# A hybrid retention and mLSTM layer on 8 cores: output projection beside the last head, layer norm by blocks, n stored at the end

### What is the reference?

```python
def hybrid_layer(x, p, S_ret, C, n, m, pos0, ...):
    proj = jnp.einsum('btd,de->bte', x, w_in).astype(F32)      # 4 retention heads, 4 mLSTM heads of 256
    ...
    ret_o, S_new = retention(rq, rk, rv, S_ret)                 # chunks of 128 tokens
    ret_o = head_norm(ret_o, ret_gn_w) * jax.nn.silu(rg)
    h, C_new, n_new, m_new = mlstm(mq, mk, mv, ig, lf, C, n, m)
    m_o = head_norm(h, mlstm_gn_w) * jax.nn.sigmoid(mo)
    mix = jnp.einsum('bte,ed->btd', jnp.concatenate([ret_o, m_o], axis=-1), w_out)
    x1 = layer_norm(DEEPNORM_ALPHA * x + mix, ln1_g, ln1_b)
    ff = jnp.einsum('btf,fd->btd', jnp.square(jax.nn.relu(jnp.einsum('btd,df->btf', x1, w_ff1))), w_ff2)
    pe = jnp.einsum('btp,pd->btd', p, w_pe) * jax.nn.sigmoid(jnp.einsum('btd,de->bte', x1, w_pe_gate))
    x2 = layer_norm(DEEPNORM_ALPHA * x1 + ff + pe, ln2_g, ln2_b)
    return x2, S_new, C_new, n_new, m_new
```

### What does the change do?

Ten of the 16 output tiles (NEARLY) are multiplied over the first 14 of 16 contraction tiles (heads 0 to 6) in the last stage, one (tile, block) at a step between the chunk's steps, and added to ALPHA times the residual. What is left of them (two contraction tiles, from a separate buffer WREM) follows in FRONT. The residual is loaded one tile at a time, the first ten by GpSimd's queue from the end of stage 7 on; memory is laid out so that these loads wait for no store. FRONT goes by token blocks, with the sums as list entries of their own. Half of the gate weights have own buffers in the place of MIXT. The last chunk's n column goes to NPB, and n is stored once at the end. SINIT is indexed from the other end, and LNGB is loaded at the start.

```diff
-RING_TILES = ([("out", i) for i in range(16)] + [("pg", i) for i in range(16)] + [("w1", i) for i in range(8)]
+RING_TILES = ([("out", i) for i in range(16)] + [("pg", i) for i in range(8)] + [("w1", i) for i in range(8)]
...
+NEARLY = 10
...
     AR.off = markA
+    X1A = AR.alloc([128, 8, TOK], F32)
     RING = [AR.alloc([128, 16, 128], BF16) for _ in range(NRING)]
-    X1 = AR.alloc([128, 16, TOK], F32)
+    X1B = AR.alloc([128, 8, TOK], F32)
...
+    WREM = AR.alloc([128, NEARLY, 256], BF16)
...
+    EARLY = [(dt, bi) for dt in range(4) for bi in range(2)] + [(dt, 2) for dt in range(4)] + [(dt, bi) for dt in range(4, NEARLY) for bi in range(3)]
+    def early_at(c, p):
+        n = 4 * c + p - 2
+        return EARLY[n:n + 1] if n >= 0 else []
...
+        def project_early(dt, bi):
+            t0, nn = FMB[bi]
+            W = ring("out", dt)
+            for c in ((0, 1, 2), (3, 4, 5), (6, 7, 8))[bi]:
+                e.wait_ge(*PB.emptied("ytr", 6, c))
+            b, n = PU.take("early", dt, bi)
+            e.wait_ge(PU.free[b], n)
+            for kt in range(14):
+                ins = e.matmul(PU.t[b][:, 0:nn], W[:, kt, :], MIXT[:, kt, t0:t0 + nn], start=(kt == 0), stop=(kt == 13))
+            ins.then_inc(PU.full[b], 1)
...
+                if st == 8:
+                    for dt, bi in early_at(c, 0):
+                        project_early(dt, bi)
...
+        def project_rest(dt, bi):
+            t0, nn = FMB[bi]
+            e.wait_ge(*wrem_in("wrem"))
+            b, n = PF.take("out", dt, bi)
+            e.wait_ge(PF.free[b], n)
+            for j in range(2):
+                ins = e.matmul(PF.t[b][:, 0:nn], WREM[:, dt, j * 128:(j + 1) * 128], MIXT[:, 14 + j, t0:t0 + nn], start=(j == 0), stop=(j == 1))
+            ins.then_inc(PF.full[b], 1)
...
+    SUM_ORDER = {1: (0, 1, 10, 2, 11, 3, 12, 4, 13, 5, 14, 6, 7, 8, 9, 15), 2: tuple(range(16))}
+    FRONT = []
+    def mix(first, second):
+        done = 0
+        for n, w in enumerate(first):
+            FRONT.append(w)
+            upto = len(second) * (n + 1) // len(first)
+            FRONT.extend(second[done:upto])
+            done = upto
...
+    OUT_ORDER = (10, 0, 11, 1, 12, 2, 13, 3, 14, 4, 15, 5, 6, 7, 8, 9)
+    mix(of_block("out", 0), of_block("sum", 0))
+    later = of_block("out", 1, OUT_ORDER) + of_block("out", 2, OUT_ORDER)
+    FRONT += later[:6]
+    FRONT.append(("stat", 0, 0))
+    mix(later[6:24], norms(0))
+    mix(later[24:] + of_block("pg", 0, range(8)), of_block("sum", 1))
+    FRONT.append(("stat", 0, 1))
+    mix(of_block("pg", 0, range(8, 16)), norms(1))
+    mix(of_block("pg", 1, range(8)), of_block("sum", 2))
+    FRONT.append(("stat", 0, 2))
+    mix(of_block("pg", 1, range(8, 16)), norms(2))
+    FRONT += of_block("pg", 2, range(16))
...
+            new = SF[nxt][:, :, 256] if c < 7 else NPB[:, h, :]
+            e.scalar_tensor_tensor(new, old[:, :, 256], SD[:, c, h:h + 1], r[:, 256:258], ALU.mult, ALU.add).then_inc(PA.release("rows", hh, c), 1)
...
+        def residual(dt, bi, full, ps, release):
+            t0, nn = FMB[bi]
+            e.wait_ge(*x1_in[dt]("x1", dt))
+            e.wait_ge(*full)
+            e.scalar_tensor_tensor(x1(dt, bi), x1(dt, bi), ALPHA, ps[:, 0:nn], ALU.mult, ALU.add).then_inc(release, 1)
...
+            if kind == "out" and i < NEARLY:
+                e.wait_ge(*PU.emptied("early", i, bi))
                 e.wait_ge(*PF.filled("out", i, bi))
-                e.scalar_tensor_tensor(x1(i, bi), x1(i, bi), ALPHA, PF.tile("out", i, bi)[:, 0:nn], ALU.mult, ALU.add).then_inc(PF.release("out", i, bi), 1)
+                e.tensor_tensor(x1(i, bi), x1(i, bi), PF.tile("out", i, bi)[:, 0:nn], ALU.add).then_inc(PF.release("out", i, bi), 1)
+            elif kind == "out":
+                residual(i, bi, PF.filled("out", i, bi), PF.tile("out", i, bi), PF.release("out", i, bi))
+            elif kind == "sum":
+                add_square(1, i, bi)
...
-                if st == 8 and 0 < c < 5:
-                    load_ring(2 * c - 2)
-                    load_ring(2 * c - 1)
+                if st == 7 and c == 0:
+                    e.dma_start(out=WREM[:], in_=w_out[0:NEARLY, :, 1792:2048].rearrange("d p c -> p d c")).then_inc(wrem_in.done("wrem"), 16)
+                if st == 7 and c in (3, 4, 6, 7):
+                    e.wait_ge(*PU.filled("own", 7, {3: 8, 4: 14, 6: 20, 7: 29}[c]))
+                    if c == 7:
+                        load_x1(0)
+                        load_x1(1)
+                    for i in {3: (0, 1), 4: (2, 3), 6: (4, 5), 7: (6, 7)}[c]:
+                        load_ring(i)
+                if st == 8:
+                    for dt in (2, 3) if c == 0 else (c + 3,) if c + 3 < NEARLY else ():
+                        load_x1(dt)
+                if st == 8 and c >= 3:
+                    for i in {3: (8, 9), 4: (10, 11), 5: (12, 13), 6: (14,), 7: (15,)}[c]:
+                        load_ring(i)
...
-                    e.wait_ge(*(PA.emptied("st", hh, 7) if ret else PA.emptied("rows", hh, 7)))
-                    if ret:
-                        e.dma_start(out=dst, in_=SF[0][:, :, 0:256]).then_inc(sf_out.done("sf", hh), 16)
-                    else:
-                        e.dma_start(out=dst, in_=SF[0][:, :, 0:256]).then_inc(sf_out.done("sf0", hh), 16)
-                        e.dma_start(out=bass.AP(o_n_p.tensor, h * 256, [[1, 128], [1, 1]]), in_=SF[0][:, 0, 256:257]).then_inc(sf_out.done("sf1", hh), 16)
-                        e.dma_start(out=bass.AP(o_n_p.tensor, h * 256 + 128, [[1, 128], [1, 1]]), in_=SF[0][:, 1, 256:257]).then_inc(sf_out.done("sf", hh), 16)
+                    e.wait_ge(*PA.emptied("st", hh, 7))
+                    e.dma_start(out=dst, in_=SF[0][:, :, 0:256]).then_inc(sf_out.done("sf", hh), 16)
...
-        for i in range(NSLOT):
-            e.wait_ge(*sst_out[(127 - i) % NSLOT]("sst", 7, 15 - i))
-        e.wait_ge(*sf_out("sf", 7))
-        e.wait_ge(*small_out("ns"))
-        e.wait_ge(*PB.emptied("ytr", 7, 8))
-        e.dma_start(out=LNGB[:], in_=ln_d).then_inc(ln_in.done("ln"), 16)
-        for i in range(8):
-            e.dma_start(out=X1[:, 2 * i:2 * i + 2, :], in_=xt_own[:, 2 * i:2 * i + 2, :]).then_inc(x1_in[i].done("x1", i), 16)
+        e.wait_ge(*PO.filled("o", 7, 7))
+        e.wait_ge(*PA.filled("outer", 7, 15))
+        for dt in range(NEARLY, 16):
+            load_x1(dt)
...
+        for h in range(4):
+            for j in range(2):
+                e.dma_start(out=bass.AP(o_n_p.tensor, h * 256 + j * 128, [[1, 128], [1, 1]]), in_=NPB[:, h, j:j + 1]).then_inc(n_out.done("np", h, j), 16)
```

More of the change, by code:

```diff
@@ L182, in build_once @@
     MS0 = AR.alloc([16, 4], F32)
+    LNGB = AR.alloc([128, 4, 16], F32)
+    NPB = AR.alloc([128, 4, 2], F32)
     mixt_off = AR.off
@@ L204, in build_once @@
     AR.off = gate_end
-    SINIT = AR.alloc([128, 8, 2, 260], F32)
     SF = [AR.alloc([128, 2, 260], F32) for _ in range(2)]
@@ L242, in build_once @@
     TQ = AR.alloc([16, 256], F32)
+    SINIT = AR.alloc([128, 8, 2, 260], F32)
     s_mt, s_dw, s_iw, s_emt, s_den, s_r, s_ex = (SMP[:, i * 4:(i + 1) * 4] for i in range(7))
     AR.off = markA
+    X1A = AR.alloc([128, 8, TOK], F32)
     RING = [AR.alloc([128, 16, 128], BF16) for _ in range(NRING)]
-    X1 = AR.alloc([128, 16, TOK], F32)
+    X1B = AR.alloc([128, 8, TOK], F32)
     X1T = AR.alloc([128, 16, TOK], BF16)
@@ L253, in build_once @@
     TMPF = [AR.alloc([128, 384], F32) for _ in range(5)]
-    LNGB = AR.alloc([128, 4, 16], F32)
     LNA = AR.alloc([128, 2, 16], F32)
+    WREM = AR.alloc([128, NEARLY, 256], BF16)
     LASTW = [X1T[:, 2 * i:2 * i + 2, :].rearrange("p a b -> p (a b)")[:, 0:2048].rearrange("p (f c) -> p f c", f=8) for i in range(8)]
@@ L259, in build_once, with x1_tile @@
     assert AR.off <= markA, (AR.off, markA)
+    AR.off = mixt_off
+    PGX = [AR.alloc([128, 16, 128], BF16) for _ in range(8)]
+    assert AR.off <= markA, (AR.off, markA)
+    def x1_tile(dt):
+        return X1A[:, dt] if dt < 8 else X1B[:, dt - 8]
     const_first = Sig(nc, "const_first", tab, 16)
@@ L272, in build_once @@
     small_out = Sig(nc, "small_out", tab, 16)
-    x1_in = [Sig(nc, "x1_in%d" % i, tab, 16) for i in range(8)]
-    ln_in = Sig(nc, "ln_in", tab, 16)
+    x1_in = [Sig(nc, "x1_in%d" % i, tab, 16) for i in range(16)]
+    n_out = Sig(nc, "n_out", tab, 16)
     pt_in = Sig(nc, "pt_in", tab, 16)
@@ L277, in build_once @@
     last_in = [Sig(nc, "last_in%d" % i, tab, 16) for i in range(8)]
+    pgx_in = [Sig(nc, "pgx_in%d" % i, tab, 16) for i in range(8)]
+    wrem_in = Sig(nc, "wrem_in", tab, 16)
     ring_in = [Sig(nc, "ring_in%d" % i, tab, 16) for i in range(NRING)]
@@ L423, in part, with ring @@
             ins.then_inc(PU.full[b], 1)
+        def ring(*key):
+            i = RING_N[key]
+            e.wait_ge(*ring_in[i % NRING](*key))
+            return RING[i % NRING]
+        def project_early(dt, bi):
[8 more added lines that the diff above has]
```

(115 more changed lines are left out.)

5 lines of the change are left out of this document (removed).

### What did one profiled run look like?

The page is one execution under the profiler, slowest core; times in us unless marked ns, Lnnn a source line. Parts: engine busy times, 40 slices in busy tenths (PEclk is TensorE's granted clock), DMA queues, the critical chain, the costliest instruction groups (busy, mean ns, idle before and its releaser), DMA issues.

```text
span 2329.4 us, 42386 instructions; the slowest of 8 cores (2303.7 to 2329.4 us)
## 1 busy us (share of the span) xinstructions
PE 2137.8 (92%) x14658; PEld 1391.6 (60%) x14658; DVE 1007.2 (43%) x2394; ACT 580.4 (25%) x1294; POOL 239.6 (10%) x414
## 2 busy tenths in 40 slices
PE   5899999999899888974998999999999999999895
PEld 2454576666566666642654666666666666666554
DVE  1241125556545454555477532333333333232377
ACT  0001012542434535363134211101001010101135
POOL 2220022121100000011000000000000000000000
PEclk9999999999899999975999999999999999999997
DMA  9576463773755657347922534444444444444512
GB/s 170 85 107 96 82 108 99 169 144 98 168 128 137 145 108 142 87 112 161 231 37 54 96 69 73 75 79 74 73 73 77 76 75 73 74 77 78 100 41 107
DMA packets 119950, 236.34 MB, mean 101 GB/s; under 512 B 10274, under 2 KB 90274, under 8 KB 112194
## 3 DMA queue, kind: packets, MB, share of 16 engines
q0 software_dynamic: 38016, 144.40, 38.1%
q1 hardware_dynamic: 46914, 55.68, 8.3%
q10 hardware_dynamic: 34816, 33.56, 4.5%
HBM read 333.75 MB, written 44.24 MB: 162 GB/s over the span
## 4 chain that ended last, share of the span: by engine, by line
PE 79%; DMA 7%; DVE 5%; issue 5%; ACT 3%; ACTq 0%; POOL 0%; DVEq 0%; another core or an unknown queue 0%; SPq 0%; POOLq 0%
PE ps L631 19%; PE ps L640 15%; PE ps L416 9%; PE ps L378 9%; PE ps L422 8%; PE ps L592 4%; PE ps L617 3%; PE ps L655 2%; PE ps L652 2%; DMA n_p<-arena 2%; DMA arena<-xt_pre 1%; PE ps L497 1%; PE ps L509 1%; DMA C_s<-arena 1%; DMA arena<-st_C 1%
## 5 line engine op out<-in xcount | busy, mean ns | idle before, releaser
L631 PE MATMUL ps<-arena 128*128 128x384 bf16 (+1 forms) x3072 | 452.6, 310 | 0.0
L631 PEld LDWEIGHTS ps<-arena 128*128 128x128 bf16 x3072 | 300.6, 98 | 150.8
L640 PE MATMUL ps<-arena 128*128 128x384 bf16 (+1 forms) x2304 | 339.5, 310 | 2.9 <-issue 2.9
L422 PE MATMUL ps<-arena 128*128 128x256 bf16 (+1 forms) x2304 | 292.6, 284 | 3.7 <-issue 3.6
L640 PEld LDWEIGHTS ps<-arena 128*128 128x128 bf16 x2304 | 225.0, 98 | 117.4 <-issue 4.5
L1375 ACT ACTIVATE arena<-ps 128x384 f32<-128x384 f32 (+1 forms) x192 | 88.4, 460 | 705.7 <-PE ps L631 705.7
L422 PEld LDWEIGHTS ps<-arena 128*128 128x128 bf16 (+1 forms) x2304 | 224.9, 101 | 56.3 <-issue 19.5
L378 PE MATMUL ps<-arena 128*128 128x512 bf16 x1024 | 227.8, 384 | 30.1 <-DMA arena<-xt_pre 24.0
L1150 DVE TENSOR_TENSOR arena<-arena 128x384 bf16<-128x384 f32 (+1 forms) x192 | 99.9, 520 | 353.9 <-ACT arena L1375 353.9
L416 PE MATMUL ps<-arena 128*128 128x384 bf16 (+1 forms) x1536 | 239.6, 311 | 0.0
L1163 DVE TENSOR_TENSOR arena<-arena,ps 128x384 f32<-128x384 f32 (+1 forms) x288 | 148.3, 515 | 202.0 <-PE ps L640 159.1
(11 more groups left out here) (185 smaller groups left out, 2033.1 us busy)
## 6 DMA issues: line engine op xcount, KB each, us to landing
arena<-w_ff_t POOLq DMA_DIRECT2D x128, 512.0 KB, 6.2
arena<-w_in_t POOLq DMA_DIRECT2D x48, 1024.0 KB, 11.6
arena<-st_ret SPq DMA_DIRECT2D x64, 256.0 KB, 3.8
retS_s<-arena ACTq DMA_DIRECT2D x64, 256.0 KB, 3.7
arena<-st_C SPq DMA_DIRECT2D x64, 256.0 KB, 3.5
C_s<-arena ACTq DMA_DIRECT2D x64, 256.0 KB, 2.8
arena<-xt_own SPq DMA_DIRECT2D x8, 1040.0 KB, 15.3
arena<-w_out_t POOLq DMA_DIRECT2D x16, 512.0 KB, 11.3
```

The source lines that it names most:

```text
L422: ins = e.matmul(PU.t[b][0:np_, 0:256], XT[:, dt, i * 128:i * 128 + np_], W[:, dt, :], start=(dt == 0), stop=(dt == 15))
L631: ins = e.matmul(PF.t[b][:, 0:nn], W[:, kt, :], X1T[:, kt, t0:t0 + nn], start=(kt == 0), stop=(kt == 15))
L640: ins = e.matmul(PF.t[b][:, 0:nn], W[:, fl, (dt % 2) * 128:(dt % 2) * 128 + 128], HT[:, s % 2, fl, t0:t0 + nn], start=(fl == 0), stop=(fl ...
```

### How fast was the old version?

| what | value |
|---|---|
| time, median of 3 runs | 2331.91 us |
| the profiled execution: time, span of its slowest core | 2331.74 us, 2329.4 us |
| TensorE matmul (PE) busy | 2137.8 us, 92% |
| VectorE (DVE) busy | 1007.2 us, 43% |
| ScalarE (ACT) busy | 580.4 us, 25% |
| chain that ended last: PE, DMA, DVE, issue | 79%, 7%, 5%, 5% |
| of the chain: output projection (L592), gate projection (L617), stores of n_p | 4%, 3%, 2% |

### What was predicted before the run?

It took n_p store stalls, a last stage with TensorE underfilled, and the front's matmuls and layer-norm wait as the costs: 35 + 63 + 10 - 8 = 100 us saved, 2232 us predicted, range 2200 to 2272 us.

### Did it help?

New time over old: 0.9976, so close to no change.

The changed kernel takes 2324.25 us against 2330.01 us of the kernel before (medians of 20 runs each). The ratio is 0.9976, 95% interval 0.9967 to 0.9986: a gain of 0.24%, some 6 us, where 100 us were forecast.

The account below looks back on a forecast made before the run.

Parts of the forecast that it names:

- the last stage: Last head's mLSTM stage: 420 output-projection matmuls fill TensorE there, and the stage grows only 8 us over its present 93.
- the front: Behind the last stage: it loses 63 us of output-projection matmuls, and norm by blocks takes 10 us off.
- the n stores: Two mLSTM stages: storing n_p at the end removes stalls of 23.06 and 21.63 us, counted as 35 us for the two.
- 106 less 22, some 84 us: An earlier head's stage, filled with projection matmuls: its 106 us would be some 84 us without the n_p store's stall.
- block order would spare 10 us: Front, layer norm before the gate projection: block 0 comes earlier in order, VectorE still sets the start, 10 us off.
- The way to the other side: Last two stages: added loads hold back state loads, stages grow by over 125 us, about 2357 us; slower has chance 0.02.

### Why was the prediction wrong?

The main cause of the measured outcome: the output projection moved into the last stage gave back there what it took from the front. The last stage grew by 31.1 us (78.9 to 110.0) and the front shrank by only 26.6 us (269.5 to 242.9; medians of the cores). What is left agrees in size with the end of the n stores alone (ratio 0.9975, interval 0.9921 to 1.0029, against 0.9976 for the whole change): on the slowest core the last stage begins 10.6 us earlier (1025.3 to 1014.7) and the feed-forward 5.2 us earlier, and the kernel gained 0.24%. Of the 100 us forecast, 46 are missing in the front, some 30 at the n stores and 23 in the last stage.

- **The n stores, forecast 35 us, measured about 5.** The step that failed was to count most of the two stalls (35 of 44.7 us) as time lost, and in the same way to take a filled stage without its stall as "106 less 22, some 84 us". A wait on the chain is time that it took there, not time that its removal gives: TensorE was busy 17.6 us of the 23.06 us of such a stall, and the stage behind it was 8.4 us longer than the one without a store, which took 98.2 us and not 84. With the n stores changed alone the feed-forward began 5.6 us earlier on the median core.
- **The last stage, forecast 8 us longer, measured 31.** The present length was read wrong: it was taken as 93 us, starting where a projection of the stage before still ran; it was 75.4 to 81.2 us over the cores. And the room in it was overrated. On core 0, TensorE's busy time rose from 44.8 to 93.6 us: the early matmuls cost 68.7 us, the chunks' own matmuls 20 us less at the higher clock (93.6 - 68.7 = 24.9 against 44.8, granted 0.93 against 0.50). Idle time fell from 32.3 to 16.7 us. So 68.7 us were paid by 20 of clock, 15.5 of idle time and 33.2 of a longer stage. With the same matmuls in a block behind the chunks, chunks and block took 64.0 and 64.4 us on this core, so that the interleaving hid 18 us.
- **The front, forecast 63 + 10 us shorter, measured 26.6.** Matmuls of 55 us left it (115.6 us before; 47.6 + 12.9 us after), 8 less than forecast, as those that stayed cost more each. The step that failed was that block order would spare 10 us of TensorE's waits: on core 0 its idle time in the front grew from 18.4 to 42.3 us, and the granted clock fell from 0.97 to 0.89. The new list puts each sum of the first token block directly behind its residual, where the old one worked one tile behind, so that VectorE waits for ScalarE's square at every step, and in the norm each waits for the other. With the order of these entries alone changed, and every operation kept, the front took 208.4 us and the kernel 0.9836 of the time before (interval 0.9754 to 0.9918). This 34.5 us is most of the 46 us by which the front was overrated, and it is shown to be the order's. That such waits show because the matmuls that moved had covered them is argued, not tested.
- **The way to the other side**, stages held back by the loads at a DMA share of 0.97, did not happen: no transfer of the state stands in the chain of the changed stage on core 0, and with the early matmuls out of it the chunks took 64.7 us beside the same residual loads, with eight weight tiles loaded later. It was close: with half of the early matmuls left out TensorE's busy time fell by 23.9 us and the stage by only 10.2 us on core 0, and there a state load took 16.38 us.

### What carries over to other kernels?

Moving matmuls into a stage where TensorE looks idle paid here by the idle time that they really filled and by the clock that they brought. Before counting them as saved, ask also what they covered where they stood. Waits that showed there cost their own length and came with a lower clock. Where two engines hand tiles to each other inside one list of steps, put the consumer one step behind, so that the cycle is one engine's work and not the sum of both. The length of a wait on the chain was far above what its removal gave here; the same stage without that wait, elsewhere in the trace, was the better guide.

### What did the runs show that was not expected?

The last stage without its fill took 64.0 us on core 0 for the chunks that took 77.1 us before, at nearly the same clock (0.53 against 0.50): inside it the chain waited 26 us for transfers of the state instead of 38.7. That the weight tiles, loaded in this stage before and behind it in this run, made the difference was not tested by itself.

A store of 512 bytes can take as long to land as one of 256 KB. The stores of n_p in the kernel before, and the stores of the head's state C_p of 256 KB, issued just ahead of them by the same queue, time from issue to landing on core 7:

```profile
DMA to landing us min/median/max: 7.2/13.8/23.1
...
DMA to landing us min/median/max: 2.2/10.2/18.4
```

The 256 KB stores of the sample states, by another queue, have a median of 3.1 us on the page of the changed kernel. So the place and the traffic beside it count; what share the 4-byte elements have in it, no run here separates.
